# Sliding-window attention weights turned by VectorE and DMAs instead of TensorE, and PV moved to the end of the body

## The chip, the cores and the metric

The kernel runs on one core of one Trainium2 chip. The metric is the device time of one execution in microseconds (us); lower is better. A core has TensorE (PE in the profile, its weight loads PEld), VectorE (DVE), ScalarE (ACT), GpSimd (POOL) and SyncE (SP, which here only issues DMAs), and 16 DMA engines. All data is fp32. A product is made of three matmuls on operands that are split into a high and a low part.

## The reference

Two layers of one block (latent attention "mla", then sliding-window attention "swa") and a second block (stick-breaking attention beside a gated recurrence), on 512 tokens with 2048 features. The change touches the swa layer only: 32 query heads of 64 dims, 4 key/value heads, window 128.

```python
def swa_sink_attention(q, k, v, sinks):
    ...
    s = jnp.einsum('bnqhgd,bnkhd->bnhgqk', qb, kw).astype(jnp.float32) * (D ** -0.5)
    ...
    s = jnp.where(valid[None, :, None, None], s, NEG_INF)
    m = jnp.maximum(jnp.max(s, axis=-1, keepdims=True), sink)
    e = jnp.exp(s - m)
    p = e / (jnp.sum(e, axis=-1, keepdims=True) + jnp.exp(sink - m))
    o = jnp.einsum('bnhgqk,bnkhd->bnqhgd', p.astype(v.dtype), vw)
    ...
def first_block(...):
    ...
        x = x + (y * jax.nn.silu(gate)) @ w_out
```

## The kernel before

The layers run one after the other. Each streams its weights from HBM in tiles of 1 MB (`raw`), which ScalarE copies to the high part (`hi`, L603, `w_hi`) and VectorE subtracts to the low part (`lo`, L611, `w_lo`), four pieces of 128x512 to a tile. TensorE multiplies a tile by 48 matmuls of 512 columns (`multiply`, L637 to L639).

The swa layer takes two heads (a pair) per body, 16 pairs, in 17 bodies: body i projects pair i (`q_tile` into `pp[0]`, `gate_tile` into `pp[1]`) and does the attention of pair i-1. Bodies 1 to 15 do both (`proj and attn`), body 16 does the attention of the last pair beside the first pieces of the output projection (`early_output`). Every engine has its own program, written out by hand in a fixed order, and they meet in semaphores: each named step of a program (`q.did`) raises its engine's semaphore, and `q.at("V.norm1")` waits for VectorE's step norm1 of this body. An engine does its instructions strictly in the written order.

In one body before the change:

- TensorE (`swa_T`): scores of head 0 and half of head 1 into PSUM (L1891, L1892), a piece of the q tile, the rest of the scores, three pieces of the q tile, `turn(0)` and `turn(1)` (14 transposes of 128x128 against the identity, L1901 and L1905), two pieces of the gate tile, `pv` (ten matmuls, L1919 and L1920, of the transposed weights by the values), the last two pieces of the gate tile.
- VectorE (`swa_V`): the gate's evacuation (L2086), `maxima` (mask and row maximum, L2056), `normalise` (L2064 to L2070), the w_lo pieces, `turned_lo` (low part of the turned weights, from PSUM, L656), the rotary arithmetic of the next pair's queries (L2118 to L2123: steps q_cos, q_turn, q_sin, qr), the low parts of the queries, `sum_rows` (L2129), the product with the gate (L2145, step y).
- ScalarE (`swa_A`): exponentials (L1977), the w_hi pieces, `turned_hi` (L652), the high parts of the queries (steps q_hi0, q_hi1), the lower rows of PV's result (L1990).
- GpSimd (`swa_G`): copies the keys, sinks and values of the pair into small buffers (L2160, L2164, L2168).
- SyncE loads the tiles and stores y, one pair at a time.

The mla layer already turns its weights in the way that the change brings to swa: `turn_blocks` (L1141) transposes 32x32 blocks on VectorE into `turned`, 16 DMAs (`gather_dmas`, L1149: eight issued by SyncE, eight by ScalarE) move the blocks to their partitions in `gathered`, ScalarE copies two halves to the high part, GpSimd subtracts two halves to the low part (L656).

Of the kernel before, what the change touches and what calls it, by code (L numbers as in the profile page):

```python
# [48 lines left out]
SLOT_OF = [0, 4, 7, 9]  # L49
TURN_PIECES = ((0, 0, 2), (0, 2, 2), (1, 1, 1), (1, 2, 2), (2, 2, 2), (3, 3, 1))  # L50
# [11 lines left out]
def columns(table, sizes):  # L62
    at = 0
    for name, n in sizes:
# [76 lines left out]
        "A": ("exp00 exp01 exp02 exp03 sink0 tanh exp10 exp11 exp12 exp13 sink1 pt_hi00 pt_hi01 pt_hi10 pt_hi11 "  # L141
              "q_hi0 q_hi1 y_low0 y_low1").split(),
        "V": ("gate ready00 minus00 ready01 minus01 ready10 minus10 sum0 inv0 norm0 ready11 minus11 silu sum1 inv1 "
              "norm1 pt_lo00 pt_lo01 pt_lo10 pt_lo11 q_cos q_turn q_sin qr q_lo0 q_lo1 y_sum00 y_sum01 y_sum10 "
              "y_sum11 y").split(),
        "G": "keys sink pair".split(),
# [219 lines left out]
def build(nc, x, positions, sinks, params, consts, w, out):  # L366
# [6 lines left out]
    with ExitStack() as ctx:  # L373
# [1091 lines left out]
        def pipelined(q, body, phase, after, lookahead=True):  # L1465

            units = PHASES[phase][1]
            if not lookahead:
                body(q, 0, True, False)
                with loop(q.eng, 1, units) as i:  # L1470
# [4 lines left out]
            with loop(q.eng, 1, units - 1) as i:  # L1475
# [393 lines left out]
        SUM_BANK = [po, ps[2]]  # L1869

# [5 lines left out]
        def swa_T(q, i, proj, attn):  # L1876
# [897 lines left out]
```

## Time and profile before

| | |
|---|---|
| time, median of 3 runs | 2133.67 us (2133.04 to 2134.4) |
| the profiled execution: its own time | 2133.97 us |
| its span | 2132.2 us |
| busy over the span: PE, PEld | 2113.9 us (99%), 1765.3 us (83%) |
| DVE, ACT, POOL | 1424.9 us (67%), 966.5 us (45%), 192.2 us (9%) |
| swa bodies 1 to 16 | from 782.4 us to about 1207 us of the span |

Busy time is the sum of an engine's instruction durations, overlaps counted once. Matmuls overlap (each is shown with its whole latency), so PE's own pace is read from the distance of their starts. A group's line in the timeline gives start, duration, engine, line, operation, tiles, and in brackets how long the engine sat idle before it and for what.

### The profile page before, as it was taken

The numbers are of one execution on the slowest core, as the hardware profiler recorded it, in microseconds if no ns is written. First come the engines' busy times: TensorE is split into PE (matmuls) and PEld (weight loads), VectorE is DVE, ScalarE is ACT, GpSimd is POOL, SyncE is SP. The second block draws the span as 40 slices with busy tenths as digits, with TensorE's granted clock in tenths as the row PEclk, the third lists the DMA queues.
The fourth block names the chain that finished last, engine by engine and source line by source line (L and its number), as shares of the span: only waits on it lengthen the run. The fifth ranks groups of instructions, "written<-read, shape, count | busy, mean of one in ns | idle before, by whom it ended". The sixth has DMA issues, their size and how long they took to land. (4 is left out here: it accounts for less than half of the span.)

```text
span 2132.2 us, 30679 instructions
## 1 busy us (share of the span) xinstructions
PE 2113.9 (99%) x9996; PEld 1765.3 (83%) x9996; DVE 1424.9 (67%) x2667; ACT 966.5 (45%) x1876; POOL 192.2 (9%) x197
## 2 busy tenths in 40 slices
PE   9999999999999999999999999999999999999999
PEld 7888888888888888888888888888888888888887
DVE  6677777777733578888888733676767676769432
ACT  6444444444422445555555633544554545456221
POOL 0111111112201010000000122200000000003000
PEclk9999999999999999999999999999999999999999
DMA  7324434335633623333333734532424233235642
GB/s 228 94 79 109 109 108 109 108 106 173 206 85 100 189 74 86 85 86 86 87 88 89 228 107 118 165 105 65 114 82 116 74 107 94 80 110 153 205 120 69
DMA packets 388403, 244.95 MB, mean 115 GB/s; under 512 B 13313, under 2 KB 361217, under 8 KB 388353
## 3 DMA queue, kind: packets, MB, share of 16 engines
q1 hardware_dynamic: 382592, 239.39, 39.4%
q10 hardware_dynamic: 5760, 4.92, 0.9%
q8 instruction: 28, 0.46, 0.1%
q14 instruction: 23, 0.18, 0.0%
HBM read 210.33 MB, written 24.12 MB: 110 GB/s over the span
## 5 line engine op out<-in xcount | busy, mean ns | idle before, releaser
L637 PE MATMUL pp<-act_hi,w_hi 128*128 128x512 f32 x2304 | 905.0, 393 | 3.9 <-DVE w_lo L611 2.1
L639 PE MATMUL pp<-act_hi,w_lo 128*128 128x512 f32 x2304 | 898.1, 390 | 0.0
L638 PE MATMUL pp<-act_lo,w_hi 128*128 128x512 f32 x2304 | 897.7, 390 | 0.0
L611 DVE TENSOR_TENSOR w_lo<-raw,w_hi 128x512 fp32r<-128x512 f32 x680 | 455.3, 702 | 299.9 <-ACT w_hi L603 298.9
L603 ACT ACTIVATE w_hi<-raw 128x512 fp32r<-128x512 f32 (+1 forms) x684 | 395.4, 624 | 422.6 <-PE pp L639 243.7
L637 PEld LDWEIGHTS pp<-act_hi,w_hi 128*128 128x128 f32 x2304 | 433.3, 188 | 93.4 <-DVE w_lo L611 3.0
L639 PEld LDWEIGHTS pp<-act_hi,w_lo 128*128 128x128 f32 x2304 | 432.8, 188 | 91.3
L638 PEld LDWEIGHTS pp<-act_lo,w_hi 128*128 128x128 f32 x2304 | 433.3, 188 | 86.0 <-issue 0.2
L1977 ACT ACTIVATE s_prob<-ps,s_minus 128x256 f32<-128x256 f32 x96 | 44.8, 471 | 104.9 <-DVE s_minus L2056 97.8
L656 POOL TENSOR_TENSOR pT_lo<-gathered,pT_hi 128x640 fp32r<-128x640 f32 x30 | 46.5, 1571 | 366.9 <-ACT pT_hi L652 366.9
L1299 ACT ACTIVATE prob<-ps,minus,q_scale 128x512 f32<-128x512 f32 (+1 forms) x64 | 39.0, 614 | 78.3 <-DVE minus L1379 78.3
L637 PE MATMUL ps<-act_hi,w_hi 128*128 128x512 f32 x176 | 69.3, 394 | 0.0
L639 PE MATMUL ps<-act_hi,w_lo 128*128 128x512 f32 x176 | 68.5, 389 | 0.0
L638 PE MATMUL ps<-act_lo,w_hi 128*128 128x512 f32 x176 | 68.5, 389 | 0.0
L1683 POOL TENSOR_TENSOR acc<-acc,square 128x512 f32<-128x512 f32 x30 | 41.1, 1371 | 253.0 <-ACT square L1609 252.1
L1526 POOL TENSOR_TENSOR act_lo<-y_lru,act_hi 128x512 fp32r<-128x512 f32 x7 | 11.1, 1619 | 568.5 <-ACT act_hi L1516 568.5
L2056 DVE CUSTOM_DVE_ANT_0 ps<-ps,s_con,s_sink 128x256 f32<-128x256 f32 x96 | 48.7, 547 | 6.2 <-DVEq L2053 5.6
L2070 DVE TENSOR_SCALAR s_prob<-s_prob,s_inv 128x256 f32<-128x256 f32 x128 | 47.0, 427 | 1.1
L1660 DVE TENSOR_TENSOR xT<-pp,xT 128x512 f32 (+1 forms) x28 | 19.3, 689 | 32.1 <-PE pp L639 32.1
L638 PEld LDWEIGHTS ps<-act_lo,w_hi 128*128 128x128 f32 x176 | 33.0, 188 | 7.3 <-issue 0.5
L637 PEld LDWEIGHTS ps<-act_hi,w_hi 128*128 128x128 f32 x176 | 33.0, 188 | 7.3 <-issue 0.2
L639 PEld LDWEIGHTS ps<-act_hi,w_lo 128*128 128x128 f32 x176 | 33.0, 188 | 6.9
(419 smaller groups left out, 2804.0 us busy)
## 6 DMA issues: line engine op xcount, KB each, us to landing
raw<-w_in SPq DMA_DIRECT2D x48, 1024.0 KB, 5.9
raw<-swa_w_in SPq DMA_DIRECT2D x36, 1024.0 KB, 5.6
raw<-mla_w_in SPq DMA_DIRECT2D x23, 1024.0 KB, 5.8
raw<-mla_w_out SPq DMA_DIRECT2D x16, 1024.0 KB, 6.7
raw<-swa_w_out SPq DMA_DIRECT2D x16, 1024.0 KB, 6.2
raw<-w_out SPq DMA_DIRECT2D x16, 1024.0 KB, 7.1
x_feature_major<-xT SPq DMA_DIRECT2D x8, 1024.0 KB, 9.6
y_whole<-y_feature_major SPq DMA_DIRECT2D x7, 1024.0 KB, 6.9
```

The costliest lines, as they stand in the source:

```text
L603: q.eng.activation(dst, raw_piece(tile, p), ACT.Copy).then_inc(s_hi, tile.ups(p))
L611: q.eng.tensor_tensor(dst, raw_piece(tile, p), high, ALU.subtract).then_inc(s_lo, tile.ups(p))
L637: q.eng.matmul(psum[:, :], wh, ah, start=start and n == 0, stop=False)
L638: q.eng.matmul(psum[:, :], wh, al, start=False, stop=False)
L639: last = q.eng.matmul(psum[:, :], wl, ah, start=False, stop=stop and n == PIECE // P - 1)
L656: q.eng.tensor_tensor(out, in_, hi_part.bitcast(F32), ALU.subtract).then_inc(*q.did(step))
L1299: q.eng.activation(prob[:, OFF[b]:OFF[b] + w_], SCORE[b][:, 0:w_], ACT.Exp, bias=minus[:, b:b + 1], scale=q_scale[:, b:b + 1], accum_out=t ...
L1660: q.eng.tensor_tensor(dst, output_bank(i, k)[:, :], old, ALU.add).then_inc(*q.did(f"x{k}"))
L1683: q.eng.tensor_tensor(into, into, src[:, k, :], ALU.add).then_inc(*q.did(f"sum{f}{k}"))
L1977: q.eng.activation(s_prob[:, h, b * 2 * P:(b + 1) * 2 * P], BANKS[h][half][:, b % 2 * 2 * P:(b % 2 + 1) * 2 * P], ACT.Exp, bias=s_minus[:, ...
L2056: m = q.eng.tensor_tensor_reduce(scores, scores, sc("band")[:, b * 2 * P - half * 2 * P:(b + 1) * 2 * P - half * 2 * P], s_q_scale[:, b:b ...
L2070: m = q.eng.tensor_scalar(pr, pr, s_inv[:, h, b:b + 1], 0.5, ALU.mult, ALU.mult)
```

## The change

In bodies 1 to 15 TensorE's 14 transposes are dropped. VectorE makes four block transposes into `turned` (`turn_pair`) after both heads are normalised; SyncE and ScalarE issue eight DMAs each, of 32 partitions by 448 elements; ScalarE copies the two halves of `gathered` to the high part (128x896 each, `gathered_hi`), GpSimd subtracts the low parts (128x896 each, `turned_lo0`, `turned_lo1`). PV (`pair_pv`) goes from the middle of the gate tile to the end of the body, behind a wait for GpSimd's `turned_lo1`, and writes the banks `pt`; its row sums and the product with the gate (`low_prev`, `sum_prev`, step y_prev) move into the next body, behind the transposes. All four score groups come first on TensorE, all four maxima first on VectorE. The keys of the next body are copied on GpSimd behind the transposes of this one. Body 16 keeps the transposes of TensorE, now behind y_prev. The core of the diff:

```diff
-            q.eng.wait_ge(*q.at("V.y", body=body, phase=phase))
+            q.eng.wait_ge(*q.at("V.y" if phase == "mla" else "V.y_prev", body=body, phase=phase))
             q.eng.dma_start(y_dram[tile_at], (y_out if phase == "mla" else s_y)[:, 0, :]).then_inc(s_ystore, 16)
...
-                gather_dmas(q, SLOTS, SYNC_BANDS)
...
+                gather_dmas(q, SLOTS if phase == "mla" else PAIR_SLOTS, SYNC_BANDS)
...
+            def unit(i, store, odd=None, turned=True):
                 for k in range(tiles):
                     load_tile(q.eng, Tile(phase, i, k, odd))
-                    if phase == "mla" and k == 0 and store:
+                    if k == 0 and turned:
                         gather(i - 1)
...
+        def turn_pair(q):
+
+            rows = turned[:, :].rearrange("p (g n) -> p g n", g=QUADS)
+            for h in range(2):
+                for block, slot, n in ((0, 0, 1), (2, 1, 6)):
+                    at = (7 * h + slot) * Q32
+                    out_ = rows[:, :, at:at + n * Q32].rearrange("p g (b n) -> p b g n", n=Q32)
+                    in_ = s_prob[:, h, block * P:(block + n) * P].rearrange("p (b g n) -> p b g n", g=QUADS, n=Q32)
+                    m = q.eng.transpose(out_, in_)
+            m.then_inc(*q.did("turned"))
...
             def turn(h):
 
-                if attn:
+                if not proj:
+                    if h == 0:
+                        q.eng.wait_ge(*q.at("V.y_prev"))
                     q.eng.wait_ge(*q.at(f"V.norm{h}"))
...
+            def pair_pv():
+
+                q.eng.wait_ge(*q.at("G.turned_lo1"))
+                if not isinstance(i, int) or i >= 2:
+                    q.eng.wait_ge(*q.at("V.y_prev"))
+                for half, parts in enumerate((((0, 0, 0, 2), (1, 2, 1, 1)), ((2, 4, 0, 2), (1, 3, 0, 1), (3, 6, 1, 1)))):
+                    bank = PAIR_BANK[half]
+                    for n, (j, at, to, blocks) in enumerate(parts):
+                        both = pair[:, j, :, :].rearrange("p d n -> p (d n)")
+                        q.eng.matmul(pair_tokens(bank[:, :], to, blocks), both, pair_slots(s_pT_hi, at, blocks),
+                                     start=n == 0, stop=False, skip_group_check=True)
+                        m = q.eng.matmul(pair_tokens(bank[0:HD2, :], to, blocks), pair[:, j, 0, :], pair_slots(s_pT_lo, at, blocks),
+                                         start=False, stop=n == len(parts) - 1, skip_group_check=True)
+                    m.then_inc(*q.did(f"pv{half}"))
...
@@ -1923,15 +1968,15 @@
 
             if attn:
                 q.eng.wait_ge(*q.at("V.q_lo1", i - 1))
-                q.eng.wait_ge(*q.at("G.keys", i))
+                q.eng.wait_ge(*q.at("G.keys", i - 1))
             scores(0, 0)
             scores(0, 1)
             scores(1, 0)
+            scores(1, 1)
             if attn:
                 piece(q_tile, 0, pp[0])
                 if not proj:
                     early_output(q, 2, 0, 1)
-                scores(1, 1)
                 piece(q_tile, 1, pp[0])
             piece(q_tile, 2, pp[0])
             piece(q_tile, 3, pp[0])
@@ -1958,6 +2003,9 @@
                 early_output(q, 2, 5, 6)
             piece(gate_tile, 2, pp[1])
             piece(gate_tile, 3, pp[1])
+            if proj and attn:
+                q.eng.wait_ge(*q.at("G.pair"))
+                pair_pv()
...
+            def low_prev(half):
+
+                if attn and (not isinstance(i, int) or i >= 2):
+                    q.eng.wait_ge(*q.at(f"T.pv{half}", i - 1))
+                    q.eng.activation(s_y_low[0:HD2, half, :], PAIR_BANK[half][HD2:P, :], ACT.Copy).then_inc(*q.did(f"low_prev{half}"))
+
+            def gathered_hi(half):
+                if attn and proj:
+                    q.eng.wait_ge(s_turned[half], lin(8 * QUADS * QUADS * (H1 - 1), 8 * QUADS * QUADS, i))
+                    copy_hi(q, half_of(s_pT_hi, half, PAIR_SLOTS), half_of(gathered, half, PAIR_SLOTS), f"turned_hi{half}", rest=half == 1)
...
                 y_hi(q, 2, range(8, 10))
             weights(1, 1)
             sink(1)
+            this_hi(0)
+            if attn:
+                q.eng.wait_ge(*q.at("V.gate"))
+                q.eng.activation(s_th[:, :], s_gate, ACT.Tanh, scale=0.5).then_inc(*q.did("tanh"))
+            low_prev(0)
+            low_prev(1)
+            this_hi(1)
             this_hi(2)
             this_hi(3)
+            if attn and proj:
+                q.eng.wait_ge(*q.at("V.turned"))
+                gather_dmas(q, PAIR_SLOTS, SCALAR_BANDS)
...
             next_hi(0)
             next_hi(1)
+            gathered_hi(0)
             if proj:
                 q.eng.wait_ge(*q.at("V.qr"))
                 copy_hi(q, s_q_a[0:HD2, :], s_q[0:HD2, :], "q_hi0")
                 copy_hi(q, s_q_b[HD2:P, :], s_q[HD2:P, :], "q_hi1", rest=not attn)
+            gathered_hi(1)
             low_rows(0)
             low_rows(1)
             next_hi(2)
...
+            def sum_prev(half):
+
+                q.eng.wait_ge(*q.at(f"A.low_prev{half}"))
+                for h in range(2):
+                    to = s_y_sum[h * HD2:(h + 1) * HD2, half * 2 * P:(half + 1) * 2 * P]
+                    q.eng.tensor_tensor(to.rearrange("p (b a n) -> p b a n", b=2, a=QUADS), head_tokens(PAIR_BANK[half][0:HD2, :], h),
+                                        head_tokens(s_y_low[0:HD2, half, :], h), ALU.add).then_inc(*q.did(f"sum_prev{half}{h}"))
             maxima(0, 0)
             maxima(0, 1)
             maxima(1, 0)
+            maxima(1, 1)
             normalise(0)
             first_lo(1)
+            normalise(1)
+            if attn and proj:
+                q.eng.wait_ge(*q.at("V.norm1"))
+                turn_pair(q)
             this_lo(0)
             this_lo(1)
-            maxima(1, 1)
             if attn:
+                if not isinstance(i, int) or i >= 2:
+                    sum_prev(0)
+                    sum_prev(1)
+                    q.eng.wait_ge(s_ystore, lin(16 * (H1 - 2), 16, i))
+                    q.eng.wait_ge(*q.at("V.sum_prev11"))
+                    q.eng.tensor_tensor(s_y[:, 0, :], s_y_sum[:, :], s_y[:, 1, :], ALU.mult).then_inc(*q.did("y_prev"))
                 q.eng.wait_ge(*q.at("A.tanh"))
                 if not isinstance(i, int) or i >= 2:
-                    q.eng.wait_ge(*q.at("V.y", i - 1))
+                    q.eng.wait_ge(*q.at("V.y_prev"))
                 q.eng.scalar_tensor_tensor(s_y[:, 1, :], s_th[:, :], 1.0, s_gate, ALU.add, ALU.mult).then_inc(*q.did("silu"))
-            normalise(1)
             this_lo(2)
             this_lo(3)
...
+            if attn:
+                if not (isinstance(i, int) and i == 1):
+                    q.eng.wait_ge(*q.at("A.sink1", i - 1))
+                q.eng.tensor_copy(s_sink[:, :, :], s_sinks[:, :, bass.ds((i - 1) * 2, 2)]).then_inc(*q.did("sink"))
+                if not (isinstance(i, int) and i == 1):
+                    q.eng.wait_ge(*q.at("T.pv1", i - 1))
+                for place, src in ((0, s_v_hi), (1, s_v_lo)):
+                    m = q.eng.tensor_copy(pair[:, :, place, :], src[:, :, bass.ds((i - 1) // PAIRS_PER_KV * HD2, HD2)].bitcast(F32))
+                m.then_inc(*q.did("pair", rest=not proj))
+            if proj:
+                if attn:
+                    q.eng.wait_ge(*q.at("T.s11"))
+                    q.eng.wait_ge(*q.at("V.turned"))
+                else:
+                    q.eng.wait_ge(*q.at("V.v_lo1", phase="kv", body=0))
+                for dst, src in ((pairk_hi, s_k_hi), (pairk_lo, s_k_lo)):
+                    m = q.eng.tensor_copy(dst[:, :], src[:, bass.ds(i // PAIRS_PER_KV, 1), :].bitcast(F32).rearrange("p o s -> p (o s)"))
+                m.then_inc(*q.did("keys"))
+            if proj and attn:
+                for half in range(2):
+                    q.eng.wait_ge(*q.at(f"A.turned_hi{half}"))
+                    sub_lo(q, half_of(s_pT_lo, half, PAIR_SLOTS), half_of(gathered, half, PAIR_SLOTS),
+                           half_of(s_pT_hi, half, PAIR_SLOTS), f"turned_lo{half}")
```

How it stands on ScalarE, in body 15 (the last one that projects), from the second sink exponential on. `w_hi<-raw` are weight pieces, `s_q_a` and `s_q_b` the high parts of the queries, which the next body's scores need. Before:

```order
L652 ACTIVATE s_pT_hi<-pt 128x512 [waits tensor_steps]
L652 ACTIVATE s_pT_hi<-pt 128x384 [waits tensor_steps]
L652 ACTIVATE s_pT_hi<-ps 128x512 [waits tensor_steps]
L652 ACTIVATE s_pT_hi<-ps 128x384 [waits tensor_steps]
L603 ACTIVATE w_hi<-raw 128x512 [waits pieces_used,raw1]
L603 ACTIVATE w_hi<-raw 128x512 [waits pieces_used]
L652 ACTIVATE s_q_a<-s_q 64x512 [waits vector_steps]
L652 ACTIVATE s_q_b<-s_q 64x512
L1990 ACTIVATE s_y_low<-po 64x512 [waits tensor_steps]
L1990 ACTIVATE s_y_low<-ps 64x512 [waits tensor_steps]
```

And now:

```order
L1153 DMA gathered<-turned 32x448 [waits vector_steps]
L1153 DMA gathered<-turned 32x448 x7
L604 ACTIVATE w_hi<-raw 128x512 [waits pieces_used,raw1]
L604 ACTIVATE w_hi<-raw 128x512 [waits pieces_used]
L653 ACTIVATE s_pT_hi<-gathered 128x896 [waits gathered_half0]
L653 ACTIVATE s_q_a<-s_q 64x512 [waits vector_steps]
L653 ACTIVATE s_q_b<-s_q 64x512
L653 ACTIVATE s_pT_hi<-gathered 128x896 [waits gathered_half1]
L604 ACTIVATE w_hi<-raw 128x512 [waits pieces_used] x2
```

The eight DMA issues stand ahead of two weight pieces and of the first copy from `gathered`, and the second such copy (it waits for gathered_half1) stands behind both query copies, which wait for VectorE's step qr.

VectorE in the same body, before, from the rotary arithmetic on (L2118 to L2123; L2129 is `sum_rows`, L2145 step y):

```order
L2118 TENSOR_TENSOR s_q<-pp,s_cos 128x512 [waits vector_steps,pieces_used]
L2119 STREAM_SHUFFLE square<-pp 128x512
L2121 TENSOR_TENSOR square<-square,s_sin 128x512 [waits vector_steps]
L2123 TENSOR_TENSOR s_q<-s_q,square 128x512 [waits vector_steps]
L611 TENSOR_TENSOR w_lo<-raw,w_hi 128x512 [waits pieces_hi]
L656 TENSOR_TENSOR s_q_a<-s_q,s_q_a 64x512 [waits scalar_steps]
L2137 TENSOR_TENSOR s_q_b<-s_q,s_q_b 64x512 [waits scalar_steps]
L2129 TENSOR_TENSOR s_y_sum<-po,s_y_low 64x256 [waits scalar_steps]
L2129 TENSOR_TENSOR s_y_sum<-po,s_y_low 64x256
L2129 TENSOR_TENSOR s_y_sum<-ps,s_y_low 64x256 [waits scalar_steps]
L2129 TENSOR_TENSOR s_y_sum<-ps,s_y_low 64x256
L2145 TENSOR_TENSOR s_y<-s_y_sum,s_y 128x512 [waits vector_steps,y_stored]
```

And now, from the row right behind the four block transposes on (L612 is the w_lo piece, L2158 the row sums of the pair before, L2178 y_prev, L2182 the silu, L2200 to L2205 the rotary arithmetic):

```order
L612 TENSOR_TENSOR w_lo<-raw,w_hi 128x512 [waits pieces_hi] x2
L2158 TENSOR_TENSOR s_y_sum<-pt,s_y_low 64x256 [waits scalar_steps]
L2158 TENSOR_TENSOR s_y_sum<-pt,s_y_low 64x256
L2158 TENSOR_TENSOR s_y_sum<-pt,s_y_low 64x256 [waits scalar_steps]
L2158 TENSOR_TENSOR s_y_sum<-pt,s_y_low 64x256
L2178 TENSOR_TENSOR s_y<-s_y_sum,s_y 128x512 [waits vector_steps,y_stored]
L2182 SCALAR_TENSOR_TENSOR s_y<-root,square 128x512 [waits vector_steps,scalar_steps]
L612 TENSOR_TENSOR w_lo<-raw,w_hi 128x512 [waits pieces_hi] x3
L2200 TENSOR_TENSOR s_q<-pp,s_cos 128x512 [waits vector_steps,pieces_used]
L2201 STREAM_SHUFFLE square<-pp 128x512
L2203 TENSOR_TENSOR square<-square,s_sin 128x512 [waits vector_steps]
L2205 TENSOR_TENSOR s_q<-s_q,square 128x512 [waits vector_steps]
```

The row sums and the product of the pair before now stand ahead of the rotary arithmetic, where they stood behind it.

## Rows read from the trace of the kernel before

**Rows 1.** Windows, one swa body: busy time (and instructions) of each engine, PEclk, DMA.

```profile
937.00:963.00 26.00, 26.00 (x134) 22.06 (x133) 21.62 (x54) 14.32 (x36) 2.16 (x5) 1.00 0.32 91
```

**Rows 2.** Timeline of TensorE: one body from its scores on, and body 16.

```profile
943.83 0.28 PE L1891 MATMUL ps<-pairk_hi,s_q_a 128*128 128x256 f32 x1
...
956.67 0.60 PE L1901 MATMUL pt<-con,s_prob 128*128 128x128 f32 x4
...
958.12 0.47 PE L637 MATMUL pp<-act_hi,w_hi 128*128 128x512 f32 x1
...
963.67 0.39 PE L1919 MATMUL po<-s_pT_hi,pair 128*128 128x512 f32 x1
...
965.28 0.40 PE L637 MATMUL pp<-act_hi,w_hi 128*128 128x512 f32 x1
...
1185.92 0.28 PE L1891 MATMUL ps<-pairk_hi,s_q_a 128*128 128x256 f32 x1
...
1196.05 0.60 PE L1901 MATMUL pt<-con,s_prob 128*128 128x128 f32 x4
```

**Rows 3.** Instructions on `pairk_hi`: duration min/median/max in ns, first and last start.

```profile
L1891 PE MATMUL ps<-pairk_hi,s_q_a x64: 277/283/283, 782.4 to 1186.6; 128*128 128x256 f32 x64
```

**Rows 4.** Timeline of VectorE: one swa body, and the first maximum of body 16.

```profile
938.70 0.87 DVE L2129 TENSOR_TENSOR s_y_sum<-po,s_y_low 64x256 f32<-64x256 f32 x2
...
944.91 0.55 DVE L2056 CUSTOM_DVE_ANT_0 ps<-ps,s_con,s_sink 128x256 f32<-128x256 f32 x1 [0.19 <-DVEq L2053]
...
948.93 1.84 DVE L2070 TENSOR_SCALAR s_prob<-s_prob,s_inv 128x256 f32<-128x256 f32 x4
...
954.23 0.16 DVE L2064 TENSOR_TENSOR s_total<-s_total,s_sinkexp 128x4 f32<-128x4 f32 x1 [0.73 <-ACT s_sinkexp L1984]
...
954.65 1.14 DVE L2070 TENSOR_SCALAR s_prob<-s_prob,s_inv 128x256 f32<-128x256 f32 x4
...
960.67 0.68 DVE L2118 TENSOR_TENSOR s_q<-pp,s_cos 128x512 f32<-128x512 f32 x1
...
962.77 0.69 DVE L2123 TENSOR_TENSOR s_q<-s_q,square 128x512 f32<-128x512 f32 x1
...
1188.46 0.55 DVE L2056 CUSTOM_DVE_ANT_0 ps<-ps,s_con,s_sink 128x256 f32<-128x256 f32 x1 [0.30 <-DVEq L2053]
```

**Rows 5.** Timeline of ScalarE and of GpSimd in the same swa body.

```profile
936.60 0.63 ACT L652 ACTIVATE s_q_a<-s_q 64x512 fp32r<-64x512 f32 x1 [3.30 <-DVE s_q L2123]
...
948.87 0.62 POOL L2160 CAST pairk_hi<-s_k_hi 128x512 fp32r x1 [9.42 <-PE ps L1892]
```

**Rows 6.** Groups of VectorE by form in the mla layer: the block transposes (busy us, mean ns).

```profile
L1141 DVE STREAM_TRANSPOSE turned<-prob 128x256 f32<-128x256 f32 x60 | 22.5, 413 | 0.5
...
L1141 DVE STREAM_TRANSPOSE turned<-prob 128x128 f32<-128x128 f32 x30 | 8.1, 269 | 0.0
```

**Rows 7.** Timeline of one mla body: VectorE, ScalarE, GpSimd.

```profile
323.07 1.81 DVE L1141 STREAM_TRANSPOSE turned<-prob 128x256 f32<-128x256 f32 x6
324.80 2.45 DVE L611 TENSOR_TENSOR w_lo<-raw,w_hi 128x512 fp32r<-128x512 f32 x4
...
337.00 0.97 DVE L1435 TENSOR_TENSOR prob<-square,prob 128x512 f32<-128x512 f32 x1
...
324.91 5.31 ACTq L1149 DMA_DIRECT2D gathered<-turned  x8
330.33 1.68 ACT L603 ACTIVATE w_hi<-raw 128x512 fp32r<-128x512 f32 x3 [6.34 <-PE pp L639]
...
334.33 3.10 POOL L656 TENSOR_TENSOR pT_lo<-gathered,pT_hi 128x640 fp32r<-128x640 f32 x2 [24.16 <-ACT pT_hi L652]
```

**Rows 8.** Instructions on `gathered`: ns min/median/max, and the landing of its DMAs.

```profile
L652 ACT ACTIVATE pT_hi<-gathered x30: 720/722/726, 149.1 to 519.9; 128x640 fp32r<-128x640 f32 x30
...
DMA to landing us min/median/max: 1.8/1.9/2.2
```

**Rows 9.** Instructions of L1435 in the mla layer (sum of two SBUF tiles), ns min/median/max.

```profile
L1435 DVE TENSOR_TENSOR prob<-square,prob x8: 693/971/980, 126.6 to 496.7; 128x512 f32<-128x512 f32 x8
```

**Rows 10.** Windows at the start: as rows 1, with PEclk third from the end.

```profile
6.00:8.00 2.00, 0.43 (x2) 0.30 (x2) 0.69 (x1) 1.06 (x2) 0.00 (x0) 1.00 1.01 376
...
10.00:11.00 1.00, 0.66 (x2) 0.50 (x2) 1.00 (x2) 1.00 (x3) 0.00 (x0) 0.50 1.06 389
```

More of the change, by code:

```diff
@@ L140 @@
         "T": "s00 s01 s10 s11 t00 t01 t10 t11 pv0 pv1".split(),
[L141 to L146, printed above, removed]
+        "A": ("exp00 exp01 exp02 exp03 sink0 exp10 exp11 exp12 exp13 sink1 tanh low_prev0 low_prev1 pt_hi00 pt_hi01 "
+              "pt_hi10 pt_hi11 turned_hi0 q_hi0 q_hi1 turned_hi1 y_low0 y_low1").split(),
+        "V": ("gate ready00 minus00 ready01 minus01 ready10 minus10 ready11 minus11 sum0 inv0 norm0 sum1 inv1 norm1 turned "
+              "sum_prev00 sum_prev01 sum_prev10 sum_prev11 y_prev silu pt_lo00 pt_lo01 pt_lo10 pt_lo11 q_cos q_turn q_sin "
+              "qr q_lo0 q_lo1 y_sum00 y_sum01 y_sum10 y_sum11 y").split(),
+        "G": "sink pair keys turned_lo0 turned_lo1".split(),
     },
@@ L767, in attention_dmas @@
                 load_tile(q.eng, Tile(f"out{n}", 0, k))
-                if phase == "mla" and k == 0:
+                if k == 0:
                     gather(units - 1)
+            if phase == "swa":
+                store_y(q, phase, units - 1, units - 3)
             for part in range(3):
                 load_y(q, n, part)
-            store_y(q, phase, units - 1, units - 2)
+            store_y(q, phase, units - 1 if phase == "mla" else units, units - 2)
             if n == 1:
@@ L1150, in gather_dmas, with half_of @@
                                         turned[a * Q32:(a + 1) * Q32, k * run:(k + 1) * run]).then_inc(s_turned[half], 16)
-        def half_of(tile, half):
-            return tile[:, 2 * half * SLOTS:2 * (half + 1) * SLOTS]
+        def half_of(tile, half, run=SLOTS):
+            return tile[:, 2 * half * run:2 * (half + 1) * run]
         def keys_of(pT, j):
@@ L1469, in pipelined @@
                 body(q, 0, True, False)
-                with loop(q.eng, 1, units) as i:
+                body(q, 1, True, True)
+                with loop(q.eng, 2, units) as i:
                     body(q, i, True, True)
@@ L1474, in pipelined @@
             body(q, 0, True, False, Tile(phase, 1, 0))
-            with loop(q.eng, 1, units - 1) as i:
+            body(q, 1, True, True, Tile(phase, 2, 0))
+            with loop(q.eng, 2, units - 1) as i:
                 body(q, i, True, True, Tile(phase, i + 1, 0))
@@ L2151, in swa_G @@
             q.body("swa", i)
-            if not attn:
-                return
-            kv = (i - 1) // PAIRS_PER_KV
-            if isinstance(i, int) and i == 1:
-                q.eng.wait_ge(*q.at("V.v_lo1", phase="kv", body=0))
-            else:
-                q.eng.wait_ge(*q.at("T.s11", i - 1))
-            for half, (dst, src) in enumerate(((pairk_hi, s_k_hi), (pairk_lo, s_k_lo))):
-                m = q.eng.tensor_copy(dst[:, :], src[:, bass.ds(kv, 1), :].bitcast(F32).rearrange("p o s -> p (o s)"))
@@ L2161, in swa_G @@
-            m.then_inc(*q.did("keys"))
-            if not (isinstance(i, int) and i == 1):
-                q.eng.wait_ge(*q.at("A.sink1", i - 1))
-            q.eng.tensor_copy(s_sink[:, :, :], s_sinks[:, :, bass.ds((i - 1) * 2, 2)]).then_inc(*q.did("sink"))
-            if not (isinstance(i, int) and i == 1):
-                q.eng.wait_ge(*q.at("T.pv1", i - 1))
-            for place, src in ((0, s_v_hi), (1, s_v_lo)):
-                m = q.eng.tensor_copy(pair[:, :, place, :], src[:, :, bass.ds(kv * HD2, HD2)].bitcast(F32))
```

49 lines of the change are left out of this document (24 added, 25 removed).

## The prediction

> **What bounds the kernel now.** First the windows, for the whole engine: over a swa body of 26 us TensorE is busy for all of it, VectorE for 21.6 us, ScalarE for 14.3 us, GpSimd for 2.2 us, and the granted clock is 1.00, its upper level [rows 1]. So TensorE sets the pace, and every other wait in the layer is hidden. Then TensorE's timeline, for the pace and the price of each part. The first body's scores start at 782.4 us [rows 3], those of body 16 at 1185.92 us [rows 2]: 403.5 us for the 15 bodies that the change alters, 26.90 us a body. In one, the 14 transposes run from 956.67 to 958.12 us, 1.45 us, and the ten matmuls of PV from 963.67 to 965.28 us, 1.61 us [rows 2]. Then the timelines of the other engines, for how late the turned weights will be in the new order; the mla layer, which turns its weights in the new way, has the durations.
>
> **What goes.** TensorE loses 1.45 us in each of 15 bodies. PV keeps ten matmuls with as many columns. If nothing else waited, a body would take 26.90 - 1.45 = 25.45 us, with PV due 25.45 - 1.61 = 23.8 us after the body's first score. That is 21.8 us in all. ScalarE loses four copies and VectorE four subtractions per body, TensorE's bound hid both.
>
> **What comes: a chain that must end by 23.8 us.** I lay the new order out from the body's first score matmul (time 0), with each engine in its written order.
>
> - The first maximum needs four score matmuls and the gate, which is evacuated before PV ends: 0.9 us (before, behind the gate, it was 944.91 - 943.83 = 1.1 us [rows 2, 4]).
> - Four maxima: from the first to the start of the scaling three of them and two small ones take 948.93 - 944.91 = 4.0 us; the two small ones are 954.65 - 954.23 = 0.4 us [rows 4]. So 3.6 us for three, 4.8 us for four: 5.7.
> - Two normalisations. The one without disturbance takes 0.4 + 1.1 = 1.5 us [rows 4]: 8.8 with the wait for its end.
> - Four block transposes, of 128 and 768 elements for each head. 128 elements take 0.27 us, 256 take 0.41 us [rows 6], so 128 more cost 0.14 us and 768 about 0.96 us; six in a row overlap (1.81 us against 2.19 us summed [rows 6, 7]). 2.2 us: **turned at 11.0 us.** Bounds: 1.8 us (the same as six in mla) and 2.5 us (no overlap, and 1.4 times mla's 1.81 us for 1.4 times its elements).
> - ScalarE then issues eight DMAs, 5.3 us [rows 7]: 16.3. The bound above is 7.4 us, if it goes by the row's bytes (448 for 320). Two w_hi at 0.55 us each (1.68 us for three [rows 7]), then the copy of half 0: 0.72 us for 640 elements [rows 8], 0.9 us for 896 (at most 1.0): 18.5. The DMAs themselves are hidden: half 0 is landed about 1.9 us [rows 8] behind its fourth issue, at 15.6, half 1 by 18.3. SyncE's eight issues run beside ScalarE's; behind them stands the next gate tile's load, whose buffer comes free only at about 17 us.
> - GpSimd subtracts half 0: 3.10 us for two of 640 [rows 7] makes 2.2 us for one of 896: **from 18.5 to 20.7 us.**
> - VectorE meanwhile, from 11.0: two w_lo at 0.61 us (2.45 us for four [rows 7]) and 0.7 us for the key copies of GpSimd, which now fall here: before, they fell on the scaling (GpSimd's row at 948.87 [rows 5]), and four scalings took 1.84 us for 1.14 us [rows 4]. Then four row sums at 0.45 us (0.87 us for two), y_prev and silu 1.3 us, three w_lo 1.85 us: 17.9. The first three of the rotary operations take 962.77 - 960.67 = 2.1 us [rows 4], so q_sin, the third, would start at 19.3.
> - But q_sin reads two SBUF tiles, and so does GpSimd's subtraction. In mla such a VectorE operation started at 337.00 us, while GpSimd worked from 334.33 to 337.43 us, and took 0.97 us instead of 0.69 us: it ended 0.55 us after GpSimd [rows 7, 9]. So q_sin waits until 20.7 and ends at 21.2, and qr ends at **21.9 us** (20.7 without the block).
> - ScalarE: the two query copies, 0.65 us each [rows 5], then the copy of half 1, 0.9 us, which stands behind them: 24.2. GpSimd's second subtraction 2.2 us: 26.4. With 0.2 us for TensorE to start, PV begins at **26.6 us** and the body lasts **28.2 us**.
>
> TensorE thus stands idle 26.6 - 23.8 = 2.8 us at the end of each body, and gives back more than the transposes: 28.2 - 26.9 = +1.3 us, 15 bodies, **+19.5 us**. VectorE's rest (two w_lo, the gate) ends about 1.9 us behind GpSimd, when PV has just ended, so it adds nothing; the first body, without row sums, meets the same block, since its first w_lo of the next tile waits for ScalarE until 17.1.
>
> The Trainium skill (SBUF — State Buffer, "SBUF: two separate sides") says that the port pair of VectorE and GpSimd is an exclusive lock: a VectorE operation with two SBUF inputs is fully blocked for the whole of a GpSimd instruction that reads SBUF, if that came first. The trace agrees (ended 0.55 us behind GpSimd). By a shared bandwidth instead, q_sin would lose perhaps half of the 1.4 us, and the sum would come to 10 us less.
>
> **Body 16.** Its `turn(0)` now waits for y_prev. Before, its first maximum came 1188.46 - 1185.92 = 2.5 us after its first score [rows 2, 4]; with VectorE held by GpSimd at the end of body 15 I take 3.3. Four maxima 4.8, two normalisations and a w_lo 3.7, row sums and y_prev 2.5: 14.3 us, against 1196.05 - 1185.92 = 10.1 us [rows 2]. TensorE's work ahead of it is the same 10.1 us: **+4.2 us**; bounds 2 and 6.
>
> **The clock.** A gap of 2.8 us may lower it. At the start TensorE worked only 0.43 us of the stretch 6 to 8 us, with a clock of 1.00, and from 10 to 11 us it was granted 0.50, 1.2 GHz [rows 10]. If that happens behind a gap, PV and the first four scores (2.1 us of the chain) take up to twice as long: 0 to 2.1 us a body. A body at the lower level has less of a gap itself, so not all can be struck; I take half the price in half the bodies, 7 x 1.05 = **+7 us**.
>
> **Sum.** 2133.97 (the profiled execution, 0.3 us above the median) + 19.5 + 4.2 + 7 = 2164.7; I say **2164 us**, 1.4% slower.
>
> **The rivals.**
>
> - *PV is never late.* The chain would have to be 2.8 us shorter than summed. For it: all durations but those for 768 and 896 elements are rows, but I place them, and each start could be earlier. Against it: VectorE alone is booked without a hole from 0.9 to 21.9 us. Time: 2134 - 15 x 1.45 + 4.2 = 2116 us, faster. It decides from a PV start below 25.3 us (28.2 - 1.3 - 1.61): above, the body is longer than before.
> - *The block doesn't fall on the rotary arithmetic*, since GpSimd comes after it or ahead. Then qr ends at 20.7, PV starts at 25.4 and a body takes 27.0 us: +1.5 + 4.2 makes 2139 us; a chain 0.3 us shorter on top makes no change.
> - *The clock falls in every body*: 15 x 2.1 = 31 us instead of 7, 2189 us.
> - *The transposes are worth nothing because TensorE wasn't the bound*: excluded, it is busy 26.00 of 26.00 us [rows 1].
>
> **How the numbers follow.** My forecast (late PV, with a few bodies at the lower clock, 2150 to 2180 us) gets 0.55, the clock in every body 0.12, the block missed 0.18, PV in time 0.15. The range 2128 to 2190 takes in all but the last. Each 0.1 us on the chain is 1.5 us on the time; bounds of the parts (transposes -0.4 to +0.3, DMA issue up to +2.1, but hidden unless it passes VectorE's 21.9, body 16 -2 to +2) lie within it. Faster by over 0.2% (4.3 us, about what a measurement can tell from no change): 0.15; within: 0.08, from the missed block; slower: 0.77.
>
> **What the profile after would show.** No transposes on TensorE in 15 bodies; PV starting 26 to 27 us after the body's first score, behind a gap of 2 to 3 us whose releaser is GpSimd's s_pT_lo; a body near 28 us. q_sin near 1.9 us long, ending some 0.55 us behind GpSimd. ScalarE's second copy from `gathered` waiting for nothing but the query copies, not for DMAs. Wrong would be: PV right behind the gate tile's last matmul (first rival), q_sin at 0.7 us (second), a releaser DMA or ScalarE's DMA issue (then 5.3 us was too little), or granted clocks below 1.00 in all bodies.

## The result and the profile after

The changed kernel takes **2173.93 us** (median of 4 runs, 2172.74 to 2175.89) against 2133.71 us before (2133.04 to 2134.4): ratio 1.019, 95% interval 1.0177 to 1.0202, slower by 40 us. 2164 was forecast, in a range of 2128 to 2190.

Where the time goes is read as before: body starts first. Instructions on `pairk_hi` (TensorE's first score matmuls) start at 781.9 us in body 1 and at 1217.13 us in body 16: 435.2 us for 15 bodies, 29.02 us a body, against 26.90 us [rows 2, 3]. That is +31.7 us. From body 16's start to the end of the span it is 2170.9 - 1217.13 = 953.8 us, against 2132.2 - 1185.92 = 946.3 us: +7.5 us. With the first body 0.5 us earlier the span is 38.7 us longer. (The traced execution is the fastest of the four, 2172.74 us, so this is 1.5 us less than the medians differ.)

The windows over three bodies (the columns of [rows 1]) show that TensorE is no longer busy throughout, and that its granted clock is below 1.00:

```profile
869.36:957.12 87.76, 79.83 (x368) 66.41 (x367) 75.27 (x162) 40.17 (x99) 22.15 (x21) 0.96 0.42 112
```

TensorE's waits over bodies 1 to 15 (us in total, times, longest):

```profile
PE pt L1947 <- POOL s_pT_lo L657: 39.4, 15, 2.9
```

One body in the timelines, from its first score at 869.36 us, VectorE, ScalarE, GpSimd and TensorE. They answer to [rows 2, 4, 5]; the transposes of TensorE are gone:

```profile
869.36 0.28 PE L1919 MATMUL ps<-pairk_hi,s_q_a 128*128 128x256 f32 x1
...
870.50 0.55 DVE L2122 CUSTOM_DVE_ANT_0 ps<-ps,s_con,s_sink 128x256 f32<-128x256 f32 x1 [1.27 <-POOL pair L2239]
...
878.29 2.22 DVE L1886 STREAM_TRANSPOSE turned<-s_prob 128x128 f32<-128x128 f32 x4
880.44 1.68 DVE L612 TENSOR_TENSOR w_lo<-raw,w_hi 128x512 fp32r<-128x512 f32 x2
...
888.72 2.10 DVE L2203 TENSOR_TENSOR square<-square,s_sin 128x512 f32<-128x512 f32 x1
890.85 0.69 DVE L2205 TENSOR_TENSOR s_q<-s_q,square 128x512 f32<-128x512 f32 x1
...
880.55 5.31 ACTq L1153 DMA_DIRECT2D gathered<-turned  x8
...
887.12 0.94 ACT L653 ACTIVATE s_pT_hi<-gathered 128x896 fp32r<-128x896 f32 x1
891.58 0.63 ACT L653 ACTIVATE s_q_a<-s_q 64x512 fp32r<-64x512 f32 x1 [3.52 <-DVE s_q L2205]
...
888.14 2.13 POOL L657 TENSOR_TENSOR s_pT_lo<-gathered,s_pT_hi 128x896 fp32r<-128x896 f32 x1 [5.56 <-ACT s_pT_hi L653]
893.92 2.07 POOL L657 TENSOR_TENSOR s_pT_lo<-gathered,s_pT_hi 128x896 fp32r<-128x896 f32 x1 [3.65 <-ACT s_pT_hi L653]
...
896.12 0.50 PE L1947 MATMUL pt<-s_pT_hi,pair 128*128 128x512 f32 x1 [2.91 <-POOL s_pT_lo L657]
...
897.19 0.63 PE L1947 MATMUL pt<-s_pT_hi,pair 128*128 128x512 f32 x1
```

The window behind this PV, at the next body's scores (the columns of [rows 1]):

```profile
899.00:900.00 1.00, 1.00 (x7) 1.00 (x7) 0.00 (x0) 0.00 (x0) 0.68 (x2) 0.50 1.08 318
```

The transposes end at 880.51 us, 11.15 us behind the first score. ScalarE issues its DMAs for 5.3 us and copies half 0, GpSimd subtracts it from 888.14 to 890.27 us. VectorE's q_sin, 0.69 us long by itself, starts in that time and lasts 2.10 us, ending 0.55 us behind GpSimd. So qr ends late, ScalarE waits 3.5 us for it, copies half 1 only then, and GpSimd's second subtraction releases TensorE at 896.12 us, 26.8 us behind the first score. The last row of the timelines is a matmul of 512 columns in the same PV, with 0.63 us; in the kernel before such a matmul takes 0.39 us [rows 2]. TensorE had stood idle 2.9 us ahead of this PV, and from 899 to 900 us its granted clock is 0.50, the level of 1.2 GHz.

Body 16, where TensorE still transposes: timelines of SyncE, ScalarE, TensorE.

```profile
1206.45 1.06 SPq L733 DMA_DIRECT2D y_feature_major<-s_y  x1
1213.20 1.47 SPq L742 DMA_DIRECT2D y_whole<-y_feature_major  x3
...
1218.63 2.19 ACT L1522 ACTIVATE act_hi<-y_whole 128x512 fp32r<-128x512 f32 x4 [4.50 <-DMA y_whole<-y_feature_major]
...
1234.30 1.11 PE L1931 MATMUL pt<-con,s_prob 128*128 128x128 f32 x4 [5.23 <-DVE s_y L2178]
```

y_prev is late in body 15, so its store and the load of y behind it are late, VectorE's split of y waits with ScalarE's, and the first maximum of body 16 comes 6.2 us behind its first score, against 2.5 us before. TensorE then waits 5.2 us for y_prev. Its granted clock is 0.88 over the first 27.9 us of body 16, against 1.00 before.

### The profile page after: what moved, and what is told of

Its sections match the earlier page's. It is cut to its first block and busy times, and to the rows that moved or that the text cites. A ratio compares the mean times of both kernels' runs of the same rounds, so it can differ in the third digit from the quotient of the medians.

```text
span 2170.9 us, 30231 instructions
## 1 busy us (share of the span) xinstructions
PE 2108.0 (97%) x9786; PEld 1754.7 (81%) x9786; DVE 1464.5 (67%) x2667; ACT 949.2 (44%) x1833; POOL 270.0 (12%) x227
## 5 line engine op out<-in xcount | busy, mean ns | idle before, releaser
L612 DVE TENSOR_TENSOR w_lo<-raw,w_hi 128x512 fp32r<-128x512 f32 x680 | 483.9, 744 | 316.3 <-ACT w_hi L604 315.2
L657 POOL TENSOR_TENSOR s_pT_lo<-gathered,s_pT_hi 128x896 fp32r<-128x896 f32 x30 | 62.9, 2097 | 137.8 <-ACT s_pT_hi L653 137.8
L1947 PE MATMUL pt<-s_pT_hi,pair 128*128 128x256 f32 (+1 forms) x75 | 28.4, 390 | 39.4 <-POOL s_pT_lo L657 39.4
L1947 PEld LDWEIGHTS pt<-s_pT_hi,pair 128*128 128x128 f32 x75 | 16.3, 217 | 49.1 <-issue 43.4
L2248 POOL CAST pairk_hi<-s_k_hi 128x512 fp32r (+1 forms) x16 | 13.7, 855 | 220.3 <-DVE turned L1886 168.0
```

Source lines behind the costliest of these rows:

```text
L612: q.eng.tensor_tensor(dst, raw_piece(tile, p), high, ALU.subtract).then_inc(s_lo, tile.ups(p))
L657: q.eng.tensor_tensor(out, in_, hi_part.bitcast(F32), ALU.subtract).then_inc(*q.did(step))
L1947: q.eng.matmul(pair_tokens(bank[:, :], to, blocks), both, pair_slots(s_pT_hi, at, blocks), start=n == 0, stop=False, skip_group_check=True)
```

## The experiments

All times are medians of 4 to 8 runs, beside runs of the kernel before on the same chip (2133.6 to 2133.8 us). "Bodies" are the distances of the first score matmuls.

**1. The copy of half 1 ahead of the query copies (ScalarE).**

```diff
             gathered_hi(0)
+            gathered_hi(1)
             if proj:
                 q.eng.wait_ge(*q.at("V.qr"))
...
-            gathered_hi(1)
```

> One edit: on ScalarE the copy of half 1 stands right behind the copy of half 0, ahead of the two query copies; nothing else moves. My theory (the copy of half 1 is late only because it stands behind query copies that wait for qr, and qr is late because q_sin is blocked while GpSimd subtracts half 0): in the body that starts at 869.36 us copy 0 ended 18.8 us behind the first score, so copy 1 ends at 19.8, GpSimd subtracts from 18.8 to 20.9 and from 20.9 to 23.0, and PV starts on time, 23.8 to 24.0 us behind the first score, with no gap. If VectorE gets in between the two subtractions, q_sin ends at 21.4 and the body lasts 25.5 us: 2174 - 15 x 3.5 = 2121 us. If q_sin stays blocked through both, qr ends near 24.2, the low part of the queries near 26.1, and the next scores wait for it: a body of 26.3 us, 2174 - 15 x 2.7 = 2133 us. Rival (half 1 is late by its DMAs, landed only when its copy now starts, 22.9 to 23.5 us): no change, 2174 us, with the copy's releaser a DMA.

Measured 2151.15 us (ratio to before 1.008, 1.0063 to 1.0097), 23 us better than the change, and worse than both numbers. Bodies are 27.46 us. The rival falls: the DMAs of half 1 had long landed, and ScalarE took it at once. PV starts 24.8 us behind the first score in the steady bodies, after a wait of 0.6 us for GpSimd's s_pT_lo. In the timelines GpSimd's two subtractions follow each other and hold VectorE through both:

```profile
910.28 4.64 POOL L657 TENSOR_TENSOR s_pT_lo<-gathered,s_pT_hi 128x896 fp32r<-128x896 f32 x2 [5.54 <-ACT s_pT_hi L653]
...
910.88 2.07 DVE L2203 TENSOR_TENSOR square<-square,s_sin 128x512 f32<-128x512 f32 x1
912.99 2.48 DVE L2205 TENSOR_TENSOR s_q<-s_q,square 128x512 f32<-128x512 f32 x1
...
917.72 0.38 PE L1919 MATMUL ps<-pairk_hi,s_q_a 128*128 128x256 f32 x1 [0.76 <-DVE s_q_b L2219]
```

q_sin gets in between the two subtractions, but the next operation, qr, is caught by the second and takes 2.48 us. So both of my cases were half right. The low part of the queries now comes last, and the next scores wait for it. What I left out is that VectorE then has no pause over 0.31 us in the body: its own work with the hold, not TensorE's, is 27.5 us long.

**2. Both copies behind the query copies.**

```diff
-            gathered_hi(0)
             if proj:
...
                 copy_hi(q, s_q_b[HD2:P, :], s_q[HD2:P, :], "q_hi1", rest=not attn)
+            gathered_hi(0)
             gathered_hi(1)
```

> One edit: on ScalarE both copies of the turned weights stand behind the two query copies, so that GpSimd subtracts nothing while VectorE does q_sin. My theory (q_sin takes 2.1 us for 0.69 because GpSimd's subtraction holds it): q_sin goes back to 0.69 us in the bodies, qr ends 20.7 us behind the first score instead of 22.2, the copies end at 23.0 and 24.0, GpSimd works from 23.0 to 27.2, PV starts at 27.4 instead of 26.8, and the kernel is 15 x 0.6 = 9 us slower, 2183 us. Rival (q_sin is slow in its new place for another reason): it stays 2.1 us, everything behind it is 1.5 us later again, PV at 28.8, 2174 + 15 x 2.1 = 2205 us.

Measured 2198.91 us (1.0306, 1.0288 to 1.0323). The body at 997.21 us:

```profile
1016.99 0.69 DVE L2203 TENSOR_TENSOR square<-square,s_sin 128x512 f32<-128x512 f32 x1
1017.72 0.69 DVE L2205 TENSOR_TENSOR s_q<-s_q,square 128x512 f32<-128x512 f32 x1
...
1020.84 4.60 POOL L657 TENSOR_TENSOR s_pT_lo<-gathered,s_pT_hi 128x896 fp32r<-128x896 f32 x2 [9.98 <-ACT s_pT_hi L653]
1022.16 3.83 DVE L612 TENSOR_TENSOR w_lo<-raw,w_hi 128x512 fp32r<-128x512 f32 x2 [1.58 <-ACT w_hi L604]
```

q_sin is back at 0.69 us (median over the bodies 693 ns), so its 2.1 us were GpSimd's. The hold has only moved: two w_lo take 3.83 us for 1.28. The time is 16 us above my number. Two back-to-back subtractions take 4.60 us, not 2 x 2.1, and TensorE's gap has grown to 3.1 to 4.1 us, with scores at 0.41 us for 0.28 in the next body in many cases, which start its chain later. By the body starts in the two traces a body is 1.64 us longer than in the change, on average. PV starts 1.17 us later (I had 0.6), and from PV's start to the next score it is 2.55 us for 2.08 (I had no change), since more PVs run at the lower clock. These two parts, 0.57 and 0.47 us in each of 15 bodies, make the 16 us.

**3. TensorE kept busy in the gap.**

```diff
             if proj and attn:
+                q.eng.wait_ge(*q.at("A.sink1"))
+                for _ in range(12):
+                    q.eng.matmul(ps[0][:, :], s_k_hi[:, 0, 0:P], s_k_hi[:, 0, :], start=True, stop=True)
                 q.eng.wait_ge(*q.at("G.pair"))
                 pair_pv()
```

> One edit: TensorE fills the gap ahead of PV with 12 matmuls of 512 columns on operands and a bank that nothing uses then (2.6 us; their result is never read), so that it is not idle for 2 to 3 us in each body. My theory (the gap lowers the granted clock at PV and at the next body's scores in most bodies, which costs 0.5 us a body and more in body 16): the clock is 1.00 in bodies 1 to 15, each lasts 28.5 us, and the time is 2174 - 8 = 2166 us. Rival (the clock falls for another reason, or low-level matmuls cost nothing since the chain on VectorE sets the body): 2174 us, bodies of 28.5 to 29.8 us as before the edit.

Measured 2166.51 us (1.0151, 1.0134 to 1.0168). Over three bodies:

```profile
868.60:954.30 85.70, 84.99 (x405) 70.40 (x403) 75.41 (x162) 40.18 (x99) 22.31 (x21) 1.00 0.42 115
```

The clock is 1.00 and nearly all bodies last 28.53 to 28.58 us, where they varied from 28.5 to 29.8. Useless matmuls made the kernel 7.4 us faster. That is the price of the lower clock in bodies 1 to 15 (7.1 us by their starts in the traces).

**4. Body 16 without the wait for y_prev.**

```diff
-        TURNED = [(pt[0], pt[1]), (ps[0], ps[1])]
+        TURNED = [(ps[0], ps[1]), (po, ps[2])]
...
-                    if h == 0:
-                        q.eng.wait_ge(*q.at("V.y_prev"))
```

> One part undone, in body 16 alone: TensorE's transposes of head 0 and 1 go to the banks ps and po that the scores have left, not to the banks pt that hold the PV of pair 14, and so don't wait for y_prev. My theory (of body 16's 7.5 us, 5.2 are TensorE's wait for y_prev ahead of the transposes): head 0 is turned when its scaling is done, near 12.5 us behind the first score instead of 17.2, and the time falls by 4 to 5 us, to 2169.5 us. Rival (VectorE does the row sums and y_prev ahead of its own share of the turned weights anyway, so TensorE only waits later, at PV): at most 1 us, 2173 us.

Measured 2170.58 us (2168.37 to 2173.33; ratio 1.0177, 1.0163 to 1.019), 3.3 us better. From body 16's start to the end it is 951.9 us for 953.8, so by the traces 1.9 us. Bodies 1 to 15 are no shorter in this trace than in that of the change, so the rest of the 3.3 us is not shown to come from this edit; the executions of this run spread over 5 us. TensorE in body 16:

```profile
1229.49 0.66 PE L1929 MATMUL ps<-con,s_prob 128*128 128x128 f32 x4 [0.52 <-DVE s_prob L2134]
...
1236.32 0.47 PE L638 MATMUL pp<-act_hi,w_hi 128*128 128x512 f32 x1 [2.34 <-DVE act_lo L1532]
1239.10 0.50 PE L638 MATMUL pp<-act_hi,w_hi 128*128 128x512 f32 x1 [1.17 <-DVE act_lo L1532]
```

The transposes start 12.6 us behind the first score, as expected, but TensorE then waits for act_lo (the low part of y), which stands behind the row sums on VectorE. The truth lies between theory and rival: with the wait for y_prev gone, TensorE waits 2.34 and 1.17 us further on.

**5. The rotary operations ahead of the row sums, as they were before the change.**

```diff
             this_lo(0)
             this_lo(1)
+            if proj:
+                multiplied(q, q_tile)
...
+                q.eng.tensor_tensor(s_q[:, :], s_q[:, :], s_spin, ALU.add).then_inc(*q.did("qr"))
             if attn:
                 if not isinstance(i, int) or i >= 2:
                     sum_prev(0)
...
             next_lo(0)
-            if proj:
-                multiplied(q, q_tile)
...
-                q.eng.tensor_tensor(s_q[:, :], s_q[:, :], s_spin, ALU.add).then_inc(*q.did("qr"))
```

> One part of the change undone: on VectorE the four rotary operations stand ahead of the row sums, y_prev and silu again, behind the first two w_lo. My theory (the block transposes and DMAs themselves end early enough, and only the queries' place behind y_prev plus GpSimd's hold make PV late): q_sin at 0.69 us, qr near 15.8 us behind the first score, the query copies no longer wait, the copy of half 1 ends at 21.0, GpSimd at 23.1, PV starts at 23.8 to 24.0 with no gap. What then stands against it is VectorE: y_prev and the next w_lo pieces have two SBUF inputs and wait out GpSimd from 18.8 to 23.1, so the low part of the queries may come only at 25 to 26.5 us and hold up the next scores: a body of 25.5 to 26.8 us, 2121 to 2140 us, 2132 taken. Rival (GpSimd or the DMAs are late by themselves): PV at 26 us or later and above 2160 us.

Measured 2153.0 us (1.0091, 1.0074 to 1.0107). q_sin takes 0.69 us, qr ends 16.5 us behind the first score (15.8 expected), and PV starts without a gap. But it starts 25.8 us behind the first score and not 23.8 to 24.0, because the gate tile ahead of it is late, and the steady body lasts 27.48 us, 0.7 us more than the top of what I expected. The row of TensorE (last) shows it waiting 1.7 us for w_lo earlier in the body, and the w_lo pieces are what GpSimd now holds:

```profile
908.89 6.35 DVE L612 TENSOR_TENSOR w_lo<-raw,w_hi 128x512 fp32r<-128x512 f32 x4
...
909.14 4.94 POOL L657 TENSOR_TENSOR s_pT_lo<-gathered,s_pT_hi 128x896 fp32r<-128x896 f32 x2 [5.54 <-ACT s_pT_hi L653]
...
909.63 0.50 PE L638 MATMUL pp<-act_hi,w_hi 128*128 128x512 f32 x1 [1.73 <-DVE w_lo L612]
```

Experiment 1 takes away most of TensorE's wait for the turned weights and experiment 5 all of it, and both end at the same body, 27.47 us. The common part is VectorE with GpSimd's 4.6 to 4.9 us in it: neither timeline shows it a pause over 0.31 us.

**6. VectorE subtracts the low parts of the turned weights itself.** On top of 5; one w_lo is also moved ahead of the row sums, and GpSimd's two subtractions go.

```diff
+            this_lo(2)
             if attn:
...
-            this_lo(2)
...
             next_lo(0)
+            if proj and attn:
+                for half in range(2):
+                    q.eng.wait_ge(*q.at(f"A.turned_hi{half}"))
+                    sub_lo(q, half_of(s_pT_lo, half, PAIR_SLOTS), half_of(gathered, half, PAIR_SLOTS),
+                           half_of(s_pT_hi, half, PAIR_SLOTS), f"turned_lo{half}")
```

> As the run with the rotary operations first, and two edits more: VectorE subtracts the two low parts of the turned weights itself, so that GpSimd does no subtraction, and one w_lo piece goes ahead of the row sums (its lateness stopped TensorE for 1.7 us). My theory (in the last two runs bodies of 27.47 us were VectorE's own total, 4.6 to 5 us of it a hold by GpSimd's two subtractions): the subtractions cost VectorE about 2.1 us (0.61 us for 512 elements makes 1.05 us for 896) instead of 4.6 to 5, its work is 25.0 us, TensorE's 25.4 us rules again, PV starts at 23.8 us, and 15 bodies save 15 x 2.0 us against 2153: 2123 us, faster than before the change. Rival (no hold: GpSimd's subtractions ran beside VectorE, and taking them over adds 2.1 us to it): bodies of 28 us or more, 2160 us.

Measured 2127.43 us (0.9973, 0.9963 to 0.9984): faster than before the change. The two edits were not run apart; but in experiment 5 VectorE had no pause over 0.2 us in a steady body, so a w_lo in another place could not have made its 27.5 us shorter. Bodies are 25.34 us at first and 25.62 us later (there VectorE has no pause over 0.2 us either), PV starts 23.7 to 23.9 us behind the first score without a gap:

```profile
858.18:985.66 127.48, 127.48 (x613) 106.15 (x611) 121.08 (x281) 66.38 (x165) 16.37 (x25) 1.00 0.47 128
```

TensorE is busy 127.48 of 127.48 us at a clock of 1.00. 4 us are missing to my number. By the traces 3.3 of them are in the bodies: I took 2.0 us off all 15, but the first two of experiment 5 were already shorter than the steady ones, and the 15 together fell by 26.7 us. Another 1.4 us are in body 16: from its start to the end it takes 960.1 us, 13.9 us more than before. There TensorE waits 7.5 us for act_lo, as in experiment 5 (0.9 us in the change), and 4.1 us for y_prev.

**7. The same, with two edits for body 16:** the banks of experiment 4, and each part of y_whole loaded when its own pairs are stored.

```diff
+            if n == 2 and part < 3:
+                stores -= units - 2 - 4 * (part + 1)
             q.eng.wait_ge(s_ystore, 16 + 16 * stores)
```

> As the run before it, and two edits for body 16: the banks of the run on body 16, and each part of y_whole is loaded when the pairs that it holds are stored, instead of all three parts when pair 13 is. My theory (body 16 costs 7.5 us more than before by the wait for y_prev and by y's late load, which puts its first maximum 3.3 us later than before, plus a lower clock in these waits): 5 to 7 us less than the run before it, 2117 us. Rival (body 16 is bound by VectorE's and ScalarE's own work): no more than 2 us less, 2121 us.

Measured 2123.42 us (0.9952, 0.9938 to 0.9966), 4.0 us less than experiment 6; 2117 was expected. ScalarE ahead of body 16's attention, where one wait of 8 us is left. SyncE issued the first three parts of y one behind the other, from 1162.4 us on, behind a weight tile and a store, and ScalarE's wait for them lasts until 1170.3 us:

```profile
1170.33 2.19 ACT L1524 ACTIVATE act_hi<-y_whole 128x512 fp32r<-128x512 f32 x4 [8.00 <-DMA y_whole<-y_feature_major]
```

In VectorE's timeline of a body of 25.63 us the two subtractions stand where they cost what they last:

```profile
955.72 2.09 DVE L657 TENSOR_TENSOR s_pT_lo<-gathered,s_pT_hi 128x896 fp32r<-128x896 f32 x2
957.73 0.69 DVE L612 TENSOR_TENSOR w_lo<-raw,w_hi 128x512 fp32r<-128x512 f32 x1
```

**8. The kernel before with TensorE's transposes done twice.**

```diff
+                        if proj:
+                            q.eng.transpose(TURNED[h][0][:, slot * P:(slot + 1) * P], s_prob[:, h, n:n + P], c("ident"))
                         m = q.eng.transpose(TURNED[h][0][:, slot * P:(slot + 1) * P], s_prob[:, h, n:n + P], c("ident"))
```

> The kernel before, with each of TensorE's 14 transposes done twice in bodies 1 to 15. It prices what the change takes away. My theory (TensorE bounds each body, so 1.45 us of transposes are worth 1.45 us): 2134 + 15 x 1.45 = 2155.5 us. Rival (another chain bounds the body and the transposes lie in its shadow): 2134 to 2140 us, and then dropping them could never have paid.

Measured 2157.82 us (1.0113, 1.0097 to 1.0128), +24.1 us, with bodies of 28.45 us: 1.55 us for 14 transposes. The gain that the change goes after is real.

**9. The loads of y ahead of a weight tile.** On top of 7.

```diff
                 if k == 0:
                     gather(units - 1)
+                    if phase == "swa":
+                        load_y(q, n, 0)
+                        load_y(q, n, 1)
             if phase == "swa":
                 store_y(q, phase, units - 1, units - 3)
-            for part in range(3):
+            for part in range(2 if phase == "swa" else 0, 3):
```

> The combined run and one edit: SyncE loads the first two parts of y_whole (pairs 0 to 7) right behind the DMAs of the last pair's blocks in body 15, ahead of the second tile of the output projection and the store of pair 14. In the combined run the three parts were issued at 1162.4 us, landed together behind that tile, and TensorE waited 4.5 us for act_lo at 1171.8 us. My theory (these 4.5 us are the landing of the parts behind 2 MB of other transfers): part 0 is issued near 1157 us, landed before body 16 starts at 1165.2, TensorE's wait shrinks to 1 us or less and the time falls by 3 to 4.5 us, to 2119.5 us. Rival (ScalarE and VectorE have the split of y and the weights to do anyway, or the next wait takes its place): no more than 1 us less, 2123 us.

Measured **2119.61 us** (0.9931, 0.9918 to 0.9945), 14 us faster than before the change and 54 us faster than the change itself. TensorE's wait of 4.5 us for act_lo in body 16 of experiment 7 has shrunk to

```profile
1168.71 0.47 PE L638 MATMUL pp<-act_hi,w_hi 128*128 128x512 f32 x1 [0.24 <-DVE act_lo L1537]
```

## Why the prediction was right, and where its sizes were off

- **TensorE as the bound, and what the transposes are worth.** Right. 1.45 us were taken, the doubled transposes cost 1.55 us each body, and the body of experiment 6 is 25.34 us for 25.45.
- **The chain to the turned weights.** Right nearly to the tenth: transposes 2.22 us (2.2), turned at 11.15 us (11.0), ScalarE's issue 5.31 us (5.3), GpSimd's half 0 from 18.8 to 20.9 us (18.5 to 20.7), second subtraction to 26.6 us (26.4), PV at 26.7 to 26.8 us (26.6) in a body with its scores at the full clock. These bodies last 28.5 us for the forecast 28.2. Half of the difference is there when PV starts: the first maximum came 1.14 us behind the first score and not 0.9. The other half is PV, which takes 1.75 us from its start to the next score and not 1.61. Together, 0.3 us x 15 = 4.5 us, they are over half of the 8 us by which the sum of my terms (30.7 us) falls short of the trace (38.7 us).
- **q_sin and GpSimd.** Right and shown both ways: 2.1 us beside a subtraction (1.9 forecast), 0.69 us where there is none (experiment 2). The Trainium skill (SBUF — State Buffer, "SBUF: two separate sides") calls the shared port pair an exclusive lock; the trace agrees, q_sin ends 0.55 us behind GpSimd. The rival by which the block is missed gave 2139 us. Experiment 5 is that rival, made on purpose, and it took 2153 us. The steady bodies were 27.48 us and not 27.0 (4.7 us in all 15, as the first two are shorter), and body 16 to the end took 958.7 us, 12.5 us more than before, for +4.2. So the rival's number was wrong, not its condition: with qr early the hold falls on other VectorE operations, and I had priced it for one operation alone. In the change itself this didn't show, because VectorE had slack behind the late qr: it is busy 25.1 us of a body of 28.5.
- **DMAs hidden.** Right: half 1 was copied at once when ScalarE came to it (experiment 1).
- **The clock.** +7 us forecast by a coarse guess, 7.4 us measured (experiment 3). That these agree is luck. The forecast had seven or eight bodies struck by 1.05 us each; the trace has 12 of the 15 bodies below 1.00 (0.94 to 0.99), and bodies of 28.5 to 29.8 us.
- **Body 16.** The term that was mis-sized most: +4.2 us with bounds 2 and 6, measured +7.5 us, outside them. I took 3.3 us for its first maximum; it came after 6.2 us. What I left out is a chain over the DMAs: y_prev late in body 15, its store (6.7 us to landing), the load of y behind it, ScalarE's and VectorE's split. I had read body 16's own engines and not what its inputs wait for. Experiment 4 shows that removing the wait for y_prev alone brings 1.9 us there by the traces. In the later kernels experiment 7 (the same and a freer load of y) brings 4.0 us and experiment 9, two loads moved, 3.8 us. The lower granted clock in body 16 (0.88) has a share in the 7.5 us that no run separates.
- **Sum.** By the trace: 15 bodies +31.7 us (19.5 + 7 = 26.5 forecast), body 16 +7.5 us (4.2), the span's start -0.5 us.

## What to carry to other kernels

Work moved off the bounding engine must end before that engine needs it, with each engine's written order in the sum; here TensorE was relieved of 1.5 us and then waited 2.0 to 2.9 us, and each reordering on ScalarE or VectorE (experiments 1, 2 and 5) only moved GpSimd's hold to other VectorE operations. So price a GpSimd operation beside VectorE at its duration on both engines, and ask whether VectorE would do it itself in less (2.09 us for 4.6 here). When a layer's bodies move, follow the inputs of its last body through the stores and loads too.

## What the runs showed of the hardware

Two GpSimd subtractions of 128x896 that follow each other took 4.60 to 4.94 us with VectorE at work, where two apart took 2.07 to 2.13 us each; in experiment 1 one VectorE operation got in between them. Filling a gap of 2.9 us on TensorE with matmuls whose result nobody reads kept the granted clock at 1.00, the level of 2.4 GHz, and gained 7.4 us. GpSimd's two copies of the values (128x256) took 0.40 us each in the change, when VectorE waited, and 0.66 and 0.86 us in experiment 1, when VectorE worked beside them.
